# Differential-attention scores as pairs of 64-row matmuls into two banks

### What does this kernel compute?

```python
def _diff_attn(q, k, v, q_pos, k_pos, rel_bias, lam):
    """q (B,Tq,H,2,d), k (B,Tk,H,2,d), v (B,Tk,H,Dv); returns (B,Tq,H,Dv)."""
    s = jnp.einsum('bqhcd,bkhcd->bhcqk', q, k).astype(jnp.float32) * (A_HALF_DIM ** -0.5)
    bias = rel_bias[_t5_bucket(k_pos[None, :] - q_pos[:, None])]
    s = s + jnp.transpose(bias, (2, 0, 1)).astype(jnp.float32)[None, :, None]
    allowed = (k_pos[None, :] // CHUNK) <= (q_pos[:, None] // CHUNK)
    s = jnp.where(allowed[None, None, None], s, -jnp.inf)
    p = jax.nn.softmax(s, axis=-1)
    w = p[:, :, 0] - lam * p[:, :, 1]
    return jnp.einsum('bhqk,bkhe->bqhe', w.astype(v.dtype), v)
```

### What does the change do?

The two halves of a head become two matmuls with 64 rows of keys and queries each, at tile positions (0, 0) and (64, 0), 128 columns, each into a bank of its own. A piece always takes two banks, one per half, with up to four blocks in each. `qT` loses its zeros and is copied by one instruction with 128 partitions. The bias is added by one matmul per bank, and each `PV` pass reads the bank of its own half.

```diff
@@ count_uses
-            for c in range(len(halves(n, x[1]))):
+            for c in range(2):
                 use((*piece, c), S_BANKS[turn["S"] % 3])
@@
-def halves(n, q):
-    j0, j1 = chunks(n)[q]
-    cut = max(j0, j1 - 256 // width_of(n))
-    return [(cut, j1)] + ([(j0, cut)] if cut > j0 else [])
@@
-    qT = sb0("qT", [128, 2, 4, 2, 128], BF16)
+    qT = sb0("qT", [128, 2, 4, 128], BF16)
@@ TensorE, QK
-                at.wait_ge(q_zero, 1)
-                for k, (j0, j1) in enumerate(halves(n, q)):
-                    b = uses[(*piece, k)][0]
-                    sc = bank[b][:, 0 : (j1 - j0) * 2 * w].rearrange("p (j c t) -> p j c t", c=2, t=w)
-                    at.wait_ge(*free(*piece, k))
-                    near_j = max(j0, last - 1) if q == 0 and k == 0 else j1
+                j0, j1 = chunks(n)[q]
+                near_j = max(j0, last - 1) if q == 0 else j1
+                sc = []
+                for c in range(2):
+                    at.wait_ge(*free(*piece, c))
+                    sc.append(bank[uses[(*piece, c)][0]])
                     if near_j < j1:
-                        pe.matmul(sc[:, near_j - j0 : j1 - j0, :, :], idb[:, :], bias[:, h, 2 - (j1 - near_j) : 2, 0:w].unsqueeze(2).to_broadcast([128, j1 - near_j, 2, w]), start=True, stop=False)
-                    for j in [*range(near_j, j1), *range(j0, near_j)]:
-                        s = key_slot(n, j)
-                        mm = pe.matmul(sc[:, j - j0, :, :], keys[:, h, s * 128 : (s + 1) * 128], qT[:, n % 2, h, :, 0:w], start=j < near_j, stop=j < near_j or j == last)
-                    mm.then_inc(full[b], 1)
+                        pe.matmul(sc[c][:, (near_j - j0) * w : (j1 - j0) * w], idb[:, :], bias[:, h, 2 - (j1 - near_j) : 2, 0:w], start=True, stop=False)
+                for j in [*range(near_j, j1), *range(j0, near_j)]:
+                    s = key_slot(n, j)
+                    for c in range(2):
+                        r = slice(64 * c, 64 * c + 64)
+                        mm = pe.matmul(sc[c][:, (j - j0) * w : (j - j0 + 1) * w], keys[r, h, s * 128 : (s + 1) * 128], qT[r, n % 2, h, 0:w], start=j < near_j, stop=j < near_j or j == last, tile_position=(64 * c, 0))
+                        if j == (near_j if near_j > j0 else j1) - 1:
+                            mm.then_inc(full[uses[(*piece, c)][0]], 1)
@@ TensorE, PV
-                        for k, (j0, j1) in enumerate(halves(n, q)):
-                            at.wait_ge(*copied("QK", n, (x, q), k))
-                            for j in range(j0, j1):
-                                o = (2 * (j - j0) + c) * w
-                                mm = pe.matmul(bank[b][0:w, c * 130 : (c + 1) * 130], PT[:, p, k, o : o + w], values[:, key_slot(n, j), x, :], start=q == 0 and k == 0 and j == j0, stop=j0 == 0 and j == j1 - 1)
+                        j0, j1 = chunks(n)[q]
+                        at.wait_ge(*copied("QK", n, (x, q), c))
+                        for j in range(j0, j1):
+                            o = (j - j0) * w
+                            mm = pe.matmul(bank[b][0:w, c * 130 : (c + 1) * 130], PT[:, p, c, o : o + w], values[:, key_slot(n, j), x, :], start=q == 0 and j == j0, stop=j0 == 0 and j == j1 - 1)
@@ ScalarE, Q
-                for c in range(2):
-                    r = slice(c * 64, (c + 1) * 64)
-                    op = act.activation(out=qT[r, n % 2, :, c, :], in_=bank[b][r, :].rearrange("p (h t) -> p h t", h=4), func=AF.Copy)
-                op.then_inc(out[b], 1)
+                act.activation(out=qT[:, n % 2, :, :], in_=bank[b][:, :].rearrange("p (h t) -> p h t", h=4), func=AF.Copy).then_inc(out[b], 1)
@@ ScalarE, QK
-                for k, (j0, j1) in enumerate(halves(n, q)):
+                j0, j1 = chunks(n)[q]
+                e = (j1 - j0) * w
+                for k in range(2):
                     b = uses[(*piece, k)][0]
-                    e = (j1 - j0) * 2 * w
                     at.wait_ge(*complete(*piece, k))
                     act.activation(out=PT[:, p % NPT, k, 0:e], in_=bank[b][:, 0:e], func=AF.Exp, scale=0.125).then_inc(out[b], 1)
@@ GpSimd, SETM
-                pool.memset(qT[:, :, :, :, :], 0.0).then_inc(q_zero, 1)
```

More of the change, by code:

```diff
@@ L592, in build_program @@
     idb_ready, ones_ready, half_ready, eps_ready, va_ones, vs_ones = (sem(n) for n in ("idb_ready", "ones_ready", "half_ready", "eps_ready", "va_ones", "vs_ones"))
-    q_zero = sem("q_zero")
     bias_prep, bias_ready = sem("bias_prep"), sem("bias_ready")
```

### Where does the old version spend its time?

One profiled execution on the slowest core, in us unless ns is written; L12 is line 12 of the kernel. 1 busy time (PEld: TensorE's weight loads), 2 busy tenths in 40 slices (PEclk: granted clock), 3 DMA queues, 4 the chain that ended last, 5 costly groups with the idle time before them and its releaser, 6 DMA issues.

```text
span 1725.3 us, 39697 instructions; the slowest of 8 cores (1711.1 to 1725.3 us)
## 1 busy us (share of the span) xinstructions
PE 1520.5 (88%) x13518; PEld 897.2 (52%) x13518; DVE 901.1 (52%) x1800; ACT 904.2 (52%) x1856; POOL 583.7 (34%) x812
## 2 busy tenths in 40 slices
PE   4577998989999888999999767999998999999984
PEld 3244755666767455666777454444444444444432
DVE  2256565545545666656564430326365553636466
ACT  2234556566776455676777532435445353545353
POOL 2455454544444555555444440100101110010012
PEclk9799999999999999999999878899999999999997
DMA  9746213242311221121111234744544555454433
GB/s 194 116 73 90 76 58 82 68 99 57 93 38 44 68 75 59 53 75 51 62 55 46 63 89 88 170 132 129 159 139 137 164 155 151 132 169 120 137 101 146
DMA packets 113895, 173.08 MB, mean 100 GB/s; under 512 B 33985, under 2 KB 74961, under 8 KB 113698
## 3 DMA queue, kind: packets, MB, share of 16 engines
q1 hardware_dynamic: 90962, 131.21, 25.4%
q0 software_dynamic: 22736, 39.33, 11.9%
HBM read 132.57 MB, written 60.00 MB: 112 GB/s over the span
## 4 chain that ended last, share of the span: by engine, by line
PE 51%; DVE 14%; DMA 12%; issue 9%; ACT 6%; POOL 4%; SPq 3%; DVEq 1%; another core or an unknown queue 0%; ACTq 0%; POOLq 0%
PE pS L837 5%; PE pA L825 5%; PE pB L825 5%; DMA vo<-T 5%; PE pB L690 4%; PE pO L799 4%; PE pA L690 4%; PE pS L825 4%; PE pM L860 3%; PE pT L860 3%; DMA w<-w_in 3%; PE pS L778 2%; SPq L1462 2%; PE pA L707 2%; PE pB L811 2%
## 5 line engine op out<-in xcount | busy, mean ns | idle before, releaser
L943 ACT ACTIVATE PT<-pS 128x512 bf16<-128x512 f32 (+2 forms) x390 | 213.9, 573 | 87.9 <-PE pS L778 87.3
L690 PE MATMUL pB<-w,xnT 128*128 128x512 bf16 x640 | 156.0, 388 | 10.8 <-DMA w<-w_in 10.5
L799 PE MATMUL pO<-VA,PT 128*128 128x130 bf16 x2176 | 146.2, 222 | 18.1 <-DVE T L1138 15.8
L690 PE MATMUL pA<-w,xnT 128*128 128x512 bf16 x640 | 153.5, 383 | 6.7 <-DMA w<-w_in 6.1
L837 PE MATMUL pS<-U,cw 128*32 128x512 bf16 (+3 forms) x2560 | 128.5, 344 | 23.2 <-DMA U<-u_scr 15.8
L799 PEld LDWEIGHTS pO<-VA,PT 128*128 128x128 bf16 x2176 | 134.2, 99 | 25.4 <-issue 22.7
L778 PE MATMUL pS<-qT,KT 128*128 128x256 bf16 x726 | 132.2, 275 | 11.9 <-ACT PT L943 11.9
L943 ACT ACTIVATE PT<-pM 128x512 bf16<-128x512 f32 (+1 forms) x194 | 111.4, 574 | 57.0 <-PE pM L778 56.7
L1179 DVE SCALAR_TENSOR_TENSOR u<-tb,pB 128x512 bf16<-128x512 f32 (+2 forms) x72 | 45.3, 629 | 131.1 <-PE pB L825 106.4
L825 PE MATMUL pA<-XN,w1a 128*128 128x512 bf16 (+2 forms) x432 | 97.4, 371 | 10.1 <-ACT tb L969 7.1
L837 PEld LDWEIGHTS pS<-U,cw 128*32 128x32 bf16 x2560 | 57.5, 99 | 82.5 <-issue 41.7
(11 more groups left out here) (202 smaller groups left out, 3196.2 us busy)
## 6 DMA issues: line engine op xcount, KB each, us to landing
U<-u_scr SPq DMA_DIRECT2D x224, 135.0 KB, 3.0
x_scr<-xg SPq DMA_DIRECT2D x33, 512.0 KB, 2.6
x1n<-x_scr SPq DMA_DIRECT2D x33, 512.0 KB, 4.6
xg<-x SPq DMA_DIRECT2D x32, 512.0 KB, 4.2
xt<-x_scr POOLq DMA_DIRECT2D x32, 512.0 KB, 6.1
y<-xt SPq DMA_DIRECT2D x32, 512.0 KB, 2.9
ko<-T SPq DMA_DIRECT2D x32, 256.0 KB, 4.4
vo<-T SPq DMA_DIRECT2D x32, 256.0 KB, 4.5
```

The lines of the kernel that those rows point to most:

```text
L690: mm = pe.matmul(bank[b][:, :], input_of(piece[1])[:, dt, :], w0[:, j, dt, :], start=dt == 0, stop=dt == 7)
L799: mm = pe.matmul(bank[b][0:w, c * 130 : (c + 1) * 130], PT[:, p, k, o : o + w], values[:, key_slot(n, j), x, :], start=q == 0 and k == 0 a ...
L943: act.activation(out=PT[:, p % NPT, k, 0:e], in_=bank[b][:, 0:e], func=AF.Exp, scale=0.125).then_inc(out[b], 1)
```

### What were the times without the change?

| what | us |
|---|---|
| runs before: median of 3 (lowest, highest) | 1765.64 (1721.37, 1844.6) |
| profiled execution | 1726.84 |
| its span on the slowest core, number 4 | 1725.3 |
| TensorE busy, matmuls | 1520.5 (88%) |
| ScalarE busy | 904.2 (52%) |
| VectorE busy | 901.1 (52%) |
| GpSimd busy | 583.7 (34%) |

### Faster or slower?

The kernel now needs 0.91% more time.

| | before | after |
|---|---|---|
| median of 7 runs, us | 1726.64 | 1742.37 |
| lowest, us | 1721.37 | 1736.37 |
| ratio, 95% interval | | 1.0091 [1.0065, 1.0118] |
| span of the profiled execution, us | 1725.3 | 1746.1 |

The changed kernel is 0.9% slower: 0.0091 x 1726.6 = 15.7 us, where +9 us were forecast. All ratios and means over the cores in this text leave out the runs in which the cores of one die had a clearly lower granted clock, the medians do not; so differences in microseconds are worked out from the ratios.

A forecast was written before the change was run, and what follows sets the result against it. The prediction took TensorE to bound the stages with long key lists. 55 us saved on score blocks against 64 us of tiling changes, nothing for ScalarE or banks, gave the profiled 1727 plus 9, about 1735 us, range 1690 to 1785.

The forecast's parts named there:

- The pair of 64-row matmuls runs side by side: Score blocks: two 64-row matmuls overlap, so a block costs 0.057 us; 1088 blocks save 55 us.
- Going into and out of the row tiling: Every score piece, 320 for the prompt: tiling changes of 0.09 + 0.11 us a pair, 64 us added.
- The kernel is bound by TensorE: Stages with long key lists: TensorE busy 186 and 195 us of 200, so score savings or losses there move the end.
- Both banks must be free before a piece starts, with three in rotation. I put nothing on that.: Start of each score piece: waiting until both its banks are free, named but given no cost.
- One copy of the queries less and up to 64 exponentials more make ScalarE near even.: ScalarE: one query copy per tile less, two exponentials instead of one for pieces of one or two blocks; near even.
- tile changes net +9: TensorE in the scores: 64 us of tiling changes against 55 us saved on blocks, net +9 us.
- pairs that do not overlap (1790 us): Score blocks at 0.114 us: nothing saved, 64 us of changes stay, about 1790 us; slower by over 2%, chance 0.28.
- the cheap change of tiling (1677 us): Score pieces: changing between row tiles and whole array costs little, 50 us won, 1677 us; faster by over 2%, chance 0.20.

### Why the prediction came out too low

The main cause of the loss is the layout of the score banks, one for each half of a head, and not the 64-row tiles. With that layout alone, over ordinary 128-row matmuls and without any change of tiling, the kernel was 1.2% slower than before (interval 0.99 to 1.42%), about 21 us; the whole change costs 0.91%, about 16 us. Nearly half of the layout's cost, 9 us, is that a piece awaits both of its banks at once and hands both over at its end; the forecast had nothing for that.

- *The pair of 64-row matmuls runs side by side, a block costs about 0.057 us instead of 0.108.* Right: the two start within 0.01 us of each other, and blocks follow at 0.055.
- *Going into and out of the row tiling costs 0.09 + 0.11 us for each piece, read from the column-tiled convolution of the same kernel.* Right: 0.095 to 0.10 in and 0.11 out. Four blocks without bias take 0.330 us plus 0.095 ahead, where they took 0.437; one block takes 0.258 where it took 0.109. Summed over the pieces that is +6.4 us on TensorE, +9 were forecast.
- *The kernel is bound by TensorE, so what it loses in the scores moves the end.* Only in part. With one change into and out of the 64-row tiling added to each piece of the kernel before, and nothing saved, TensorE had 71 us more to do and the kernel took 28 us more. The 186 to 195 busy microseconds of 200 hid waits for score banks, which shrank from 23 to 7 us on the slowest core when TensorE came later. By that share, an estimate, the tiles' +6.4 us are worth 2 to 3 us, not 9. Set against 128-row matmuls in the same two-bank layout, the 64-row tiles did not cost time but gave some back: in the mean over the eight cores the kernel before takes 1716.6 us, the layout alone 1736.2 and the changed kernel 1731.2.
- *"Both banks must be free before a piece starts, with three in rotation. I put nothing on that."* This is the step that failed: a wait that was named and put at nothing. With the kernel before changed in this alone (a piece waits for both its banks ahead of its first matmul, and signals both at its end) the kernel took 0.52% more (0.31 to 0.73%), 9 us, with every matmul as before. Seen this way, three banks served as one in work, one being emptied, one spare; taken in twos, the spare one is of no use by itself. Where only eight transposes (0.45 us) stand between two pieces, the step into a second piece of four blocks without bias rose from 0.056 to 0.50 us in the median, with the hand-over alone and in the changed kernel alike. Into a piece of one or two blocks it stayed at 0.056 with the hand-over alone, where such a piece has one bank, and rose to 0.46 in the changed kernel, where it has two.
- *One copy of the queries less and up to 64 exponentials more make ScalarE near even.* The copies are worth nothing that was measured: with the two copies put back, 22.6 us more of ScalarE, the time stayed at 0.85% above before (0.56 to 1.13%). But the sum had the small pieces' second exponential and not their second bank: with the layout alone, over 128-row matmuls, putting the pieces of one or two blocks back into one bank took about 8 us off (1736.2 to 1728.4 us in the mean over the eight cores).

So the forecast of +9 us had the right sign with some luck, through a sum that was off in both terms: tile changes net +9 where, by the estimate, no more than 2 to 3 reach the end, and 0 for the banks where the hand-over alone costs 9. The stated danger, pairs that do not overlap (1790 us), did not come; nor did the cheap change of tiling (1677 us).

What stays open: of the layout's 21 us the hand-over costs 9 and the small pieces about 8; up to 3 are the pace of two 128-column matmuls a block (0.447 us for four blocks instead of 0.437), which the changed kernel does not have. How much of the small pieces' 8 us is their second bank and how much their second exponential was not tried apart, nor was the waiting apart from the signalling. That the 64-row tiles give back some 5 us of the layout's cost fits their shorter pieces (four blocks in 0.330 us instead of 0.447), but by what path is not shown. A fourth score bank was not tried, as all eight banks of the kernel are in use.

### What carries over to other kernels?

Count a change of tiling each way (here 0.10 and 0.11 us), and compare it with what one stay in the tiling saves: four blocks of half-height work just paid for it, fewer did not. When a change regroups the buffers of a producer and a consumer, price the hand-over first: how many buffers must be free before the first instruction, and when the consumer gets the first one; here this cost 9 us, and the matmul arithmetic came to a net 6.4 us of TensorE time. And a TensorE that is busy 186 to 195 us of 200 is not yet the bound: see how much of a known addition reaches the end before a saving is counted in full.

### What did the runs show of the hardware that was not expected?

Row tiles run as separate streams. With four matmuls for rows 0 to 63 written ahead of four for rows 64 to 127, the first of the later four started 0.01 us after the first of the earlier four, not after the fourth, and the eight took 0.34 us, against 0.33 with the two rows' matmuls written in turn. The Trainium skill, TensorE: Matmul & The Clock Gate, The mechanism, says that matmuls start and end in program order; here the starts differ from that, for matmuls of different rows, and the measurement decides. The signals kept the order all the same: in this run each half's bank is signalled by that half's last matmul, and in all 320 prompt pieces of every core the half that is written last was signalled last, 0.03 to 0.06 us after the other. That shows the halves ending almost together; whether one signal on the last matmul would do for both, no run here tests.
